# Gate and up products of the second feed-forward as seven block products (Strassen-type), with the weight sums on GpSimd

### What is the reference?

```python
def swiglu(x, w_gate, w_up, w_down):
    return (jax.nn.silu(x @ w_gate) * (x @ w_up)) @ w_down
...
        yp = post_ln(yp, mp, ln2_g[l], ln2_b[l])
        yp = post_ln(yp, 0.5 * swiglu(yp, ffb_gate[l], ffb_up[l], ffb_down[l]), ln3_g[l], ln3_b[l])
```

### What does the change do?

A 1024 x 256 block of gate (or up) is cut in four: A11 and A12 are its first 128 columns with chunks 1 to 4 and 5 to 8, A21 and A22 its second. x is cut likewise: B11 and B21 are the first 272 tokens with chunks 1 to 4 and 5 to 8, B12 and B22 the other tokens. Seven parts of 4 chunks x 3 terms replace eight:

1. A11 B11 and 2. A12 B21, whose sum is the first result C11 (first columns, first tokens)
3. (A21 + A22)(B12 - B11)
4. (A21 + A22 - A11)(B22 - B12 + B11), added to part 1: U
5. (A12 - A21 - A22 + A11) B22, added to part 3: with U it is the second result C12
6. (A11 - A21)(B22 - B12), added to U: with part 3 it is the third result C22
7. A22 (B21 - B22 + B12 - B11), added to part 6: the fourth result

Banks are 0 (gate) or 3 (up) for parts 1, 4, 6, 7, bank 2 for part 2, bank 1 for 3 and 5. ScalarE keeps parts 1, 3 and U in SBUF (`keep`), VectorE adds the results (`c11`, `c12`, `c22`). GpSimd makes the four weight sums (`weight_sums`), one product of silu(gate) and up (`gated_first`) and the low of h (`low_h`), which were VectorE's. Token sums are made once, by VectorE and GpSimd, after the norm. Loads are 256 columns wide, highs and lows have one buffer each, and the loops are written out.

```diff
+                def gate_up(m):
+                    w = (gate, up)[m % 2]
+                    cols = slice(m // 2 * 256, (m // 2 + 1) * 256)
+                    if m >= 2:
+                        sp.wait_ge(q["a_low"], FROM["a_low"] + 4 * (m - 1))
+                    sp.dma_start(w_raw[m % 2][:].rearrange("p k f m -> p k (f m)"),
+                                 w[0].rearrange("(k p) f -> p k f", p=128)[:, :, cols]
+                                 ).then_inc(q[RAW_IN[m % 2]], 16)
...
+                sp.wait_ge(w_lo[0], uses[0] + ONE)
+                sp.wait_ge(w_lo[1], uses[1] + ONE)
+                gate_up(0)
                 token_stores()
+                sp.wait_ge(var_ready, 4)
+                gate_up(1)
...
+            def weight_sums(m):
+                raw = w_raw[m % 2]
+                a11, a12, a21, a22 = raw[:, 0:4, 0, :], raw[:, 4:8, 0, :], raw[:, 0:4, 1, :], raw[:, 4:8, 1, :]
+                pool.wait_ge(q[RAW_IN[m % 2]], FROM[RAW_IN[m % 2]] + 16 * (m // 2 + 1))
+                if m:
+                    pool.wait_ge(q["a_low"], FROM["a_low"] + 4 * (m - 1) + 3)
+                steps(pool.tensor_tensor(wsum12[:, 0], a21, a22, ALU.add)); steps.settle()
+                pool.tensor_tensor(wsum12[:, 1], wsum12[:, 0], a11, ALU.subtract).then_inc(q["a_sums"], 1)
+                if m == 0:
+                    pool.wait_ge(var_ready, 4)
+                pool.wait_ge(q["a_sums"], FROM["a_sums"] + 3 * m + 1)
+                pool.tensor_tensor(wsum4[:], a12, wsum12[:, 1], ALU.subtract).then_inc(q["a_sums"], 1)
+                pool.tensor_tensor(a21, a11, a21, ALU.subtract).then_inc(q["a_sums"], 1)
+            def gated_first(j):
+                f = 2 * (j % 2)
+                pool.wait_ge(q["c_out"], FROM["c_out"] + 3 * (2 * j + 1) + 2)
+                pool.wait_ge(sg_ready, FT + 2 * j + 1 + ONE)
+                pool.tensor_tensor(ht4[f][:], ht4[f][:], sg4[f][:], ALU.mult).then_inc(ht_ready, 1)
+            def low_h(j, a):
+                slot = 2 * (j % 2) + a
+                pool.wait_ge(hh_ready, FT + 2 * j + a + 1 + ONE)
+                pool.tensor_tensor(hl4[slot][:, 0:SEQ], ht4[slot][:, 0:SEQ], hh4[slot][:, 0:SEQ].bitcast(F32),
+                                   ALU.subtract).then_inc(hl_ready, 1)
+            weight_sums(0)
+            pool.wait_ge(normed, KC + 4)
+            pool.tensor_tensor(tsum[:, 0], x[:, 0:4, HALF:T], x[:, 0:4, 0:HALF], ALU.subtract
+                               ).then_inc(q["t14_ready"], 1)
+            pool.wait_ge(q["t32_ready"], FROM["t32_ready"] + 2)
+            pool.tensor_tensor(bsum[:, 3], x[:, 4:8, 0:HALF], tsum[:, 1], ALU.subtract
+                               ).then_inc(q["t14_ready"], 1)
+            for j in range(FT // 2):
+                if j:
+                    low_h(j - 1, 1)
+                weight_sums(2 * j + 1)
+                if 2 * j + 2 < GATE_UP:
+                    weight_sums(2 * j + 2)
+                gated_first(j)
+                low_h(j, 0)
+            low_h(FT // 2 - 1, 1)
...
+                def part(m, i):
+                    s = m % 2
+                    a = (0, 3)[s]
+                    bank = (a, 2, 1, a, 1, a, a)[i]
+                    if i == 0 and m >= 2:
+                        pe.wait_ge((sg_ready, ht_ready)[s], FT + m // 2 * 2 + ONE)
+                    step_of = (0, None, 1, None, 2, 3, None)[i]
+                    if step_of is not None:
+                        pe.wait_ge(q["a_low"], FROM["a_low"] + 4 * m + step_of + 1)
+                    if i in (3, 4, 5):
+                        pe.wait_ge(q["kept"], FROM["kept"] + 3 * m + i - 2)
+                    if i == 6:
+                        pe.wait_ge(q["c_out"], FROM["c_out"] + 3 * m + 3)
+                    if m == 0 and i >= 2:
+                        pe.wait_ge(q["b_low"], FROM["b_low"] + (1, 3, 2, 4, 5)[i - 2])
+                    for k in range(4):
+                        if m == 0 and i < 2:
+                            pe.wait_ge(norm_lo, KC + 4 * i + k + 1)
+                        for w, x_part in ((a_hi[i], b_hi[i]), (a_hi[i], b_lo[i]), (a_lo[i], b_hi[i])):
+                            last = nc.tensor.matmul(ps[:, bank, 0:HALF], w[:, k, :], x_part[:, k, :],
+                                                    start=(i < 3 and k == 0 and w is a_hi[i] and x_part is b_hi[i]),
+                                                    stop=(k == 3 and w is a_lo[i]), skip_group_check=True)
+                    last.then_inc(q["a_used"], 1)
...
+                    for i in range(PARTS):
+                        part(m, i)
+                        if (m, i) in back:
+                            rows_back(back[m, i])
+                for j in range(1, FT // 2):
+                    p, par = j - 1, (j - 1) % 2
+                    for s in range(2):
+                        for i in range(PARTS):
+                            part(2 * j + s, i)
+                            if s == 0 and i == 2 and j == 1:
                                 pe.wait_ge(q["yt_begun"], QT + 1)
...
+                            if i in (2, 4, 5, 6):
+                                block(p, par, 4 * s + (2, 4, 5, 6).index(i), row_block)
+                            if s == 0 and i == 3:
+                                few(p, par)
...
+            def high(m, i):
+                if i in (0, 3):
+                    act.wait_ge(q[RAW_IN[m % 2]], FROM[RAW_IN[m % 2]] + 16 * (m // 2 + 1))
...
+                    act.wait_ge(q["a_used"], FROM["a_used"] + 7 * (m - 1) + STEPS_OF[i][1])
...
+                    act.wait_ge(q["a_sums"], FROM["a_sums"] + 3 * m + i)
+                act.activation(hi_dst[i], split_src(m % 2, i), ACT.Copy).then_inc(q["a_high"], 1)
...
+                for j in range(1, FT // 2):
+                    m, more = 2 * j, j < FT // 2 - 1
+                    keep(m, 0)
+                    high(m, 3)
+                    keep(m, 1)
+                    high(m + 1, 0)
+                    keep(m, 2)
+                    gate_first(j)
+                    high(m + 1, 1)
+                    gate_high(j)
+                    high(m + 1, 2)
+                    gate_low(j)
+                    split_e(1, j - 1, j == 1)
+                    keep(m + 1, 0)
+                    high(m + 1, 3)
+                    keep(m + 1, 1)
+                    if more:
+                        high(m + 2, 0)
+                    keep(m + 1, 2)
+                    if more:
+                        high(m + 2, 1)
+                        high(m + 2, 2)
+                    copy_h(j, 0)
+                    split_e(0, j)
...
+                for k in range(KC + 1):
+                    if k < KC:
+                        act.wait_ge(scaled, KC + k + 1)
+                        affine(bh[:, k // 4, k % 4, :], x[:, k, 0:HALF], k).then_inc(norm_hi, 1)
+                    if k:
+                        act.wait_ge(norm_hi, KC + k)
+                        affine(x[:, k - 1, :], x[:, k - 1, :], k - 1).then_inc(normed, 1)
+                act.wait_ge(q["t14_ready"], FROM["t14_ready"] + 1)
+                act.activation(th[:, 0], tsum[:, 0], ACT.Copy).then_inc(q["b_high"], 1)
+                act.wait_ge(normed, 2 * KC)
+                act.activation(bh[:, 2], x[:, 4:8, HALF:T], ACT.Copy).then_inc(q["b_high"], 1)
+                high(0, 2)
+                act.wait_ge(q["t32_ready"], FROM["t32_ready"] + 1)
+                act.activation(th[:, 2], tsum[:, 2], ACT.Copy).then_inc(q["b_high"], 1)
+                act.wait_ge(q["t32_ready"], FROM["t32_ready"] + 2)
+                act.activation(th[:, 1], tsum[:, 1], ACT.Copy).then_inc(q["b_high"], 1)
+                high(0, 3)
+                act.wait_ge(q["t14_ready"], FROM["t14_ready"] + 2)
+                act.activation(bh[:, 3], bsum[:, 3], ACT.Copy).then_inc(q["b_high"], 1)
...
+            def low(m, i):
+                dve.wait_ge(q["a_high"], FROM["a_high"] + 4 * m + i + 1)
+                dve.tensor_tensor(lo_dst[i], split_src(m % 2, i), hi_dst[i].bitcast(F32), ALU.subtract
+                                  ).then_inc(q["a_low"], 1)
...
+                def c22(m):
+                    f = 2 * (m // 2 % 2) + 1
+                    dst = (sg4, ht4)[m % 2][f]
+                    dve.wait_ge(q["a_used"], FROM["a_used"] + 7 * m + 6)
+                    dve.wait_ge(q["kept"], FROM["kept"] + 3 * m + 2)
+                    dve.tensor_tensor(dst[:, HALF:T], ps[:, (0, 3)[m % 2], 0:HALF], p5[:, 0:HALF], ALU.add
+                                      ).then_inc(q["c_out"], 1)
...
+                for j in range(1, FT // 2):
+                    p, m, more = j - 1, 2 * j, j < FT // 2 - 1
+                    if j > 1:
+                        add_rows(p - 1, 7, row_block)
+                    c11(m)
+                    low(m, 3)
+                    if j == 1:
                         dve.wait_ge(q["yt_begun"], QT + 1)
                     add_rows(p, 0, row_block)
+                    low(m + 1, 0)
```

(31 more changed lines are left out.)

344 lines of the change are left out of this document (184 added, 160 removed).

### What does the profiler show before the change?

One profiled execution on the slowest core, in us unless ns is written; L12 is line 12 of the kernel. 1 busy time (PEld: TensorE's weight loads), 2 busy tenths in 40 slices (PEclk: granted clock), 3 DMA queues, 4 the chain that ended last, 5 costly groups with the idle time before them and its releaser, 6 DMA issues.

```text
span 1372.2 us, 29896 instructions
## 1 busy us (share of the span) xinstructions
PE 1293.8 (94%) x11917; PEld 1180.1 (86%) x11917; DVE 756.9 (55%) x1215; ACT 431.1 (31%) x813; POOL 241.1 (18%) x237
## 2 busy tenths in 40 slices
PE   6999999999999888999989999896999999999996
PEld 5999999999999877999956666695999999999994
DVE  4676487467737765334446666647344444344446
ACT  4322222223312225222235555316321222122224
POOL 1352044114404405000135334000000000000000
PEclk9999999999999999999989999898999999999998
DMA  4887176246625522322278665132532333333211
GB/s 140 223 214 178 57 207 194 70 133 182 186 79 171 160 55 63 66 63 78 73 237 263 205 226 170 36 89 80 162 102 85 105 97 102 107 107 102 82 61 65
DMA packets 216192, 173.95 MB, mean 127 GB/s; under 512 B 22947, under 2 KB 206418, under 8 KB 215700
## 3 DMA queue, kind: packets, MB, share of 16 engines
q1 hardware_dynamic: 209940, 155.64, 38.6%
q0 software_dynamic: 6144, 16.79, 3.7%
HBM read 168.44 MB, written 8.10 MB: 129 GB/s over the span
## 4 chain that ended last, share of the span: by engine, by line
PE 78%; DVE 11%; ACT 4%; DMA 3%; issue 3%; SPq 1%; POOL 0%; DVEq 0%; ACTq 0%
PE ps L770 44%; PE ps L899 8%; PE ps L826 7%; PE ps L796 4%; DVE dlo L1746 3%; PE ps L1255 2%; DMA draw<-in_ffa_down_dram 2%; DVE glo L1741 1%; PE ps L1226 1%; PE ps L1291 1%; PE ps L1271 1%; PE ps L1340 1%; PE ps L1003 1%; PE ps L1213 1%; ACT xh L1565 1%
## 5 line engine op out<-in xcount | busy, mean ns | idle before, releaser
L770 PE MATMUL ps<-xh,ghi 128*128 128x272 f32 x1872 | 395.1, 293 | 16.9 <-DVE xl L2010 14.2
L770 PE MATMUL ps<-xl,ghi 128*128 128x272 f32 x1872 | 388.8, 289 | 0.0
L770 PE MATMUL ps<-xh,glo 128*128 128x272 f32 x1872 | 387.4, 288 | 0.0
L770 PEld LDWEIGHTS ps<-xh,ghi 128*128 128x128 f32 x1872 | 299.5, 189 | 33.8 <-issue 17.6
L770 PEld LDWEIGHTS ps<-xl,ghi 128*128 128x128 f32 x1872 | 296.2, 190 | 0.0
L770 PEld LDWEIGHTS ps<-xh,glo 128*128 128x128 f32 x1872 | 295.3, 190 | 0.0
L1741 DVE TENSOR_TENSOR glo<-graw,ghi 128x1024 fp32r<-128x1024 f32 x117 | 144.0, 1231 | 108.0 <-ACT ghi L1392 105.8
L726 POOL COPY perm<-landing 128x1024 f32<-128x1024 f32 x64 | 140.9, 2215 | 304.0 <-DMA landing<-in_cache_cmp_kv_dram 303.9
L1816 DVE SCALAR_TENSOR_TENSOR x<-ps,x 128x544 f32<-128x544 f32 x176 | 126.8, 720 | 104.7 <-PE ps L826 104.3
L1875 DVE SCALAR_TENSOR_TENSOR yt<-ps,yt 128x512 f32<-128x512 f32 x88 | 60.6, 691 | 156.6 <-PE ps L899 156.6
L1392 ACT ACTIVATE ghi<-graw 128x1024 fp32r<-128x1024 f32 x117 | 122.7, 1049 | 30.9 <-PE ps L770 20.9
(11 more groups left out here) (344 smaller groups left out, 1492.5 us busy)
## 6 DMA issues: line engine op xcount, KB each, us to landing
landing<-in_cache_cmp_kv_dram SPq DMA_DIRECT2D x256, 128.0 KB, 2.5
page<-in_cache_sel_kv_dram SPq DMA_DIRECT2D x128, 128.0 KB, 4.9
page<-in_cache_sel_kv_dram POOLq DMA_DIRECT2D x128, 128.0 KB, 5.0
graw<-in_ffa_gate_dram SPq DMA_DIRECT2D x22, 512.0 KB, 4.9
...
```

The lines of the kernel that those rows point to most:

```text
L770: last = nc.tensor.matmul(out[:, h, 0:HALF], a[:, k, :], b[:, k, h * HALF:(h + 1) * HALF], start=(k == 0 and a is hi and b is xhi), stop=( ...
```

### What were the times without the change?

| | |
|---|---|
| median of 3 runs | 1368.21 us |
| span of the profiled execution | 1372.2 us |
| TensorE busy | 1293.8 us (94%) |
| VectorE, ScalarE, GpSimd busy | 756.9, 431.1, 241.1 us |
| windows of the second feed-forward | 981.5 to 1345.3 us of the span |

### Faster or slower?

Faster: a run takes 1.0% less time than it did.

The changed kernel takes 1355.89 us (median of 4 runs, 1352.28 to 1358.68) against 1367.88 beside it: ratio 0.990, interval 0.9873 to 0.9928. A second batch gave 1353.15 against 1369.81, ratio 0.989 (0.9844 to 0.9935). The forecast was 1350.6 in a range of 1341 to 1367.

What follows compares the result with a forecast made beforehand. The prediction took TensorE's work alone to bound the ten windows. Windows -30.1, entry +12.2 and end +0.3 gave -17.6 us on a span of 1372.2; less 4.0 for the median, 1350.6 us, range 1341 to 1367.

Steps and rivals of the forecast that it cites:

- The windows: Ten windows of the second feed-forward: 24 fewer products each, window from 36.37 to 33.36 us, -30.1 us in all.
- What had to stay hidden: In each window, VectorE, ScalarE, GpSimd and loads keep ahead of TensorE; slack before part 7 is 0.8 us.
- rival B: Inside window sets, the third result misses its 0.8 us slack: 0.5 to 1.0 us in twenty sets, +10 to +20; chance 0.11.
- Rival A: In the windows, GpSimd's four sums run in one go and block 5 waits 1.1 us each window, +11; chance 0.08.
- Rival C: In the windows, GpSimd's eleven operations cost 2.2 us each, so GpSimd and VectorE set the pace: 1374 to 1382; chance 0.11.
- The entry: From the first scaling after the norm to the first window: +12.2 us, ends +6 and +18, saved products included.
- a pause ahead of part 3: At the entry, TensorE was to pause ahead of parts 3 and 4, between 959 and 969 us.
- the serial chain of sums: At the entry, token sums, highs and lows run serially until part 4's low at 968.9; TensorE stands still some 4 us.
- The half clock of the upper end: At the entry, parts 4 to 7 at half clock after the 4 us pause, 3.0 instead of 1.5 us each: +18.
- The end: Ahead of the last blocks, the last low of h moves to GpSimd: +0.3 us.
- The sum: Whole kernel: -30.1 for the windows, +12.2 for the entry, +0.3 for the end, -17.6 us.
- The 4.0 us: Whole kernel before: median of runs 1368.2 is 4.0 us less than the profiled span 1372.2; that distance was kept.

Runs made afterwards that it cites:

- e2: Changed kernel with GpSimd's four weight sums for the first up set held until VectorE's five token lows: 425.3 us from last pre-norm addition to end, against 426.1 and 425.7.
- e3: Changed kernel with the first set's second and third results moved ahead of a copy and weight low on VectorE: 423.9 us from last pre-norm addition to end.
- e8: Changed kernel with the whole first gate and up pair made by plain block products: median of six runs 1341.22 us, ratio to the kernel before 0.9783.
- e9: The kernel before, unaltered, profiled a second time: 443.7 us from the last addition ahead of the norm to the end, against 443.5 in its first profile.

### Why was the prediction right, step by step?

**The windows** were forecast at -30.1 us and brought -28.9. The mechanism is the forecast's: 24 products fewer, TensorE busy throughout. The pitch of products into one bank is 0.126 with the changes of part in it (36 take 4.53), so one bank costs next to nothing. The window is 33.48 and not 33.36: the pieces between changes of block and part come out a little longer than before (36 products 4.53, where three halves of 3.01 are 4.52; a block behind them 1.41 instead of 1.39). What makes up that difference was not traced.

**What had to stay hidden** stayed hidden: no gap in 334.84 us. GpSimd's operation takes 1.29 us when nothing holds it (forecast 1.27), 18.4 per window with the holds; VectorE 21.3 (forecast 20). The third result waits for TensorE in every set (8.1 us in ten), and part 7 never for it, so rival B did not come; in the first window the result is done 13.7 us after the window's start and part 7 begins at 14.6, a slack of 0.9 (forecast 0.8). Rival A did not either: GpSimd's sums and VectorE's lows take turns. Rival C fell by its own number, the 1.29.

**The entry** was forecast at +12.2 and is +11.3: the first window begins 64.2 us after the addition instead of 52.9. Shifted by the 2.33 us between the additions, the forecast dates against the measured: last scaling 957.9 and 958.1, low for part 4 968.9 and 968.3, part 7 979.3 and 978.2, first window 993.7 and 992.9. Two things were wrong in it. It put a pause ahead of part 3; there the transposes filled the time, and the pause of 2.50 stands inside part 1, where GpSimd's first token sum holds VectorE (the hold itself was forecast, at 2.6; 2.76 instead of 0.44 is 2.3, for a sum that takes 2.48 and not 2.7). And it priced the serial chain of sums, the hold-offs and the queue behind them in one line of additions. e2 and e3 part them: without the hold-offs at the end of the chain 0.4 to 0.8 us, with the results first 1.8 to 2.2, so the order of VectorE's queue decided at part 7. There the forecast has a weight low of 1.22 ahead of the third result and leaves out the copy of 0.95; that its date for part 7 was still not too early is luck, since the token lows ended 1.5 us sooner than it said (975.1, shifted, against 976.6). Taking the first pair out of the seven parts altogether gave back 12.5 us (e8), all that the entry had cost and 1.2 more. The half clock of the upper end came true, of parts 4 to 7, for 4 and 5 alone (granted 0.51, 0.227 us a product, 2.7 us a part) and cost nothing, since VectorE was later.

**The end** was forecast at +0.3 and is +0.2: the last low of h on GpSimd takes 1.53 us there, held by a split.

**The sum**: -17.6 forecast; -17.4 by the profile of the changed kernel, -18.0 between the second profiles. That it came out so close is in part luck: the windows brought 1.2 us less than forecast and the entry cost 0.9 less, and the two errors nearly cancel.

The medians differ by 12.0 us in the first batch and by 16.7 in the second, and by the stretches of the table what is missing lies ahead of the changed code. The forecast's two steps there, the profiled span less 4.0 us, come to the median of the kernel before less 17.6; they take for granted that what stands ahead takes the same time in both. With 9 us of scatter there, two of the first four runs have the addition near 931 and two near 925 (by their spans), and the median of four came out 5.3 us above the forecast, another 2.6; the range was wide enough for both. The 4.0 us itself is no property of the kernel: in e9 the kernel before has a span of 1373.0 and a time of 1374.7, in the changed kernel's profile they are 1357.1 and 1358.68, so a time is some 1.6 us above its own span. The profiled execution of the kernel before was a long one, longer than the three runs of its median.
